# Alternating opening loads with decay work moved up, and queries on the shifted residual that take the first norm at eviction

## The chip, the cores and the metric

The kernel runs on one core of one Trainium2 chip. The metric is device time in microseconds (us); lower is better. Before the change three timed runs gave 2169.09, 2169.19 and 2169.28 us, a median of 2169.19 us.

## The reference

One inference step of a one-layer hybrid decoder in float32, for a prompt of 256 tokens and 8 samples of one token each (264 columns), D_MODEL = 2048:

```
proj = x @ w_in                        # 2048 x 16448: u | z | xBC | dt | gates
A = multiscale_pool(u) -> w_pool -> scale -> w_pool_br
xBC = silu(causal_conv(xBC, width 4))
dt = softplus(dt_raw + dt_bias);  a = -exp(a_log)
cum = cumsum(dt * a);  decay = exp(cum[l] - cum[s])      # 64 heads, 8 groups
y = chunked scan(x*dt, decay, B, C);  y = rmsnorm((y + d_skip*x) * silu(z))
out = (sigmoid(gp)*A + sigmoid(gs)*(y @ w_ssd_br)) @ w_out
x1 = LN(ALPHA*x + out; ln_mix)
x2 = LN(ALPHA*x1 + attention(x1 @ w_mq, memory 256 tokens, 4 heads) @ w_mo; ln_mem)
y  = LN(ALPHA*x2 + swiglu(x2); ln_ffn)
```

It also returns the new scan, convolution and pooling states and the memory keys and values.

## The kernel before, in words

**Layout.** Activations are feature-major: 16 tiles of 128 features by 264 columns. Each float32 operand is split in two fp32r parts, high (rounded) and low (the rest), and each product is three matmuls: high by high, high weight by low data, low weight by high data (`mm3`, L380 to L382). All large weights come as one stream of 688 units of 128x1024 floats (512 KB) through a ring of four slots. For each unit SyncE issues the load (L347), ScalarE makes `whi` (L849), VectorE makes `wlo` (L1357), and TensorE runs 24 matmuls of 264 columns on it. ScalarE may make unit n's high part only when TensorE has used unit n-4. `split(k)` in the ScalarE and VectorE programs stands for the next k units; all other work of these engines stands between the splits in an order written out by hand, and so do small products between TensorE's units (`between=`, `before=`). Each engine runs its own program in order and waits on semaphores.

**Opening.** SyncE loads the input `xT` in four chunks and the first weight units in the order x0 w0 x1 w1 x2 x3 w2 w3 (L351 on). GpSimd issues the small inputs: `dt_bias` and `a_log` (64 rows of 4 bytes each) at once, then `wdt`, `vecs`, `hist`, `ident`, `cmask` and `rc` after the last chunk of x has landed (L2113 on). `step_sizes` (L433 on) is the float32 product that gives dt for all heads; it waits for all small inputs. After it come weight blocks 1 and 2 (units 4 to 7 and 8 to 11), the other four tiles of the first group's convolution input. VectorE first computes the samples' convolution history (`chist`, L1414 on), then splits units 4 to 7, then takes up the dt chain (softplus), and stores its result (L1440, semaphore `dt_ready`). Three small steps of TensorE, `decays(0)` (transposes), `decays(1)` (cumulative sums) and `decays(2)` (transposes), stand after units 8, 10 and 11. VectorE copies their results at L1445 (`dA_tok`) and L1454 (`cum_sb`), with convolution blocks (L1390 to L1401) between. GpSimd then writes the sums to DRAM (L2126), writes the samples' step sizes (L2128), waits for both, reads the latter back (L2132), copies two state inputs to outputs from DRAM to DRAM (L2134, L2135), and only then reads the sums back, broadcast to 128 partitions (`cumbc`, L2145).

**Groups.** Eight groups follow; each has two z blocks and three blocks of the next group's input. In the second z block `head` (L489) runs two heads after each unit; it needs VectorE's masks `MM` (L1476), and the first of these needs `cumbc` (L1487). After the groups VectorE clears a buffer (L1614) once the output `tails` (L2159) has been stored.

**First norm and queries.** `project(0)` (the product with `w_out`) makes the residual sum, 8 output blocks of 4 units; VectorE adds it up (L1771, L1773), with the first tile's mean, the pivot, subtracted from all tiles. Two blocks of memory keys follow. Behind them the two query blocks read `xH`/`xL`, the split of the *normed and scaled* x1: VectorE multiplies by 1/sd and adds the mean term (L1854, L1855, `ln_scale`), ScalarE applies gain and bias (L1103, `ln_affine`) and writes `xH` (L1110), VectorE writes `xL` (L1859, `ln_low`), chunk by chunk of four tiles, with one weight split between chunks. TensorE's query units wait for these (`x_lo`). Then one block of values starts, and after its first unit `scores` (L761) needs all four heads' queries (`q_ready`).

The second norm is already handled another way. There the first three FFN pairs multiply the *unnormed* residual times the gain (`gain_high` L1216, `gain_low` L1937), with two more columns that hold gain and bias themselves, and VectorE corrects the result (`fix`, L1970 and L1972) with 1/sd, the mean and these two columns.

## Time and profile before

| | |
|---|---|
| median of the timed runs | 2169.19 us (2169.09 to 2169.28) |
| the profiled execution's own time | 2171.25 us |
| its span in the trace | 2169.7 us |
| TensorE busy | 98% of the span |
| VectorE / ScalarE / GpSimd busy | 68% / 52% / 7% |
| mean granted TensorE clock | 0.993 |

Busy shares are averages over the span. A wait is named by the instruction that waited and the one that released it. Times on a timeline are microseconds from the span's start. The profiled execution took 2.06 us more than the median of the timed runs.

### The profile page before, as it was taken

To read this page: it belongs to the slowest core of one execution; us is meant where nothing else is said; L and a number is where in the kernel's file an instruction comes from. 1 tells how busy PE (TensorE), PEld (TensorE's weight loads), DVE (VectorE), ACT (ScalarE), POOL (GpSimd) and SP (SyncE) were. 2 spreads that over 40 slices of the span, in tenths; PEclk is the share of its full clock that TensorE was granted. 3 is DMA by queue.
4 is the path that set the end of the run, shared out by engine and by line. 5 is a ranking of instruction groups with operands and counts; after the bars stand their busy time and mean duration, and the time that the engine had idled before them with its cause. 6 is when DMAs were issued, how large, how long until landed. Compare 5 with 4: busy or idle time off the path is not lost.

```text
span 2169.7 us, 47717 instructions
## 1 busy us (share of the span) xinstructions
PE 2123.1 (98%) x17436; PEld 2096.3 (97%) x17436; DVE 1472.4 (68%) x2354; ACT 1137.7 (52%) x1672; POOL 155.3 (7%) x287
## 2 busy tenths in 40 slices
PE   8899999999999999999999989999999999999997
PEld 8899999999999999999999988999999999999996
DVE  7688778888697988544446674886666666444445
ACT  5565665666555554434344454666666665433333
POOL 0100000000001333000000000001111110000000
PEclk9999999999999999999999999999999999999998
DMA  6545554555556998555555555458878887555552
GB/s 244 191 176 191 185 179 159 176 184 184 173 166 216 319 292 288 178 183 176 182 178 200 191 212 209 155 184 294 283 276 289 282 277 257 180 180 180 177 183 99
DMA packets 123618, 451.78 MB, mean 208 GB/s; under 512 B 15928, under 2 KB 16056, under 8 KB 121976
## 3 DMA queue, kind: packets, MB, share of 16 engines
q1 hardware_dynamic: 100800, 365.08, 48.2%
q0 software_dynamic: 22736, 85.53, 12.6%
q8 instruction: 60, 0.98, 0.2%
q14 instruction: 22, 0.18, 0.0%
HBM read 427.87 MB, written 23.99 MB: 208 GB/s over the span
## 4 chain that ended last, share of the span: by engine, by line
PE 89%; DVE 6%; ACT 2%; DMA 2%; issue 1%; POOL 0%; SPq 0%; DVEq 0%; ACTq 0%; POOLq 0%
PE G L380 25%; PE G L381 25%; PE G L382 24%; PE M L380 3%; PE M L381 3%; PE M L382 3%; DVE sb_wlo L1357 2%; PE M L489 1%; ACT sb_resid L1103 1%; ACT sb_whi L849 1%; PE M L499 1%; DMA sb_cumbc<-scr_cum 1%; DMA sb_resid<-in_xT 0%; DVE sb_resid L1640 0%; DMA sb_rc<-in_rc 0%
## 5 line engine op out<-in xcount | busy, mean ns | idle before, releaser
L1357 DVE TENSOR_TENSOR sb_wlo<-sb_raw,sb_whi 128x1024 fp32r<-128x1024 f32 x688 | 835.8, 1223 | 615.4 <-ACT sb_whi L849 614.6
L849 ACT ACTIVATE sb_whi<-sb_raw 128x1024 fp32r<-128x1024 f32 x688 | 721.3, 1057 | 743.1 <-PE G L382 616.7
L380 PE MATMUL G<-sb_xH,sb_whi 128*128 128x264 f32 (+1 forms) x3072 | 877.6, 286 | 6.4 <-DVE sb_wlo L1357 4.6
L382 PE MATMUL G<-sb_xH,sb_wlo 128*128 128x264 f32 (+1 forms) x3072 | 872.8, 284 | 0.0
L381 PE MATMUL G<-sb_xL,sb_whi 128*128 128x264 f32 (+1 forms) x3072 | 872.4, 284 | 0.0
L380 PEld LDWEIGHTS G<-sb_xH,sb_whi 128*128 128x128 f32 x3072 | 579.2, 189 | 13.3 <-issue 4.8
L381 PEld LDWEIGHTS G<-sb_xL,sb_whi 128*128 128x128 f32 x3072 | 579.0, 188 | 0.1
L382 PEld LDWEIGHTS G<-sb_xH,sb_wlo 128*128 128x128 f32 x3072 | 578.7, 188 | 0.0
L381 PE MATMUL G<-sb_hL,sb_whi 128*128 128x264 f32 x704 | 200.2, 284 | 0.0
L382 PE MATMUL G<-sb_hH,sb_wlo 128*128 128x264 f32 x704 | 199.8, 284 | 0.0
L380 PE MATMUL G<-sb_hH,sb_whi 128*128 128x264 f32 x704 | 199.3, 283 | 0.0
L381 PE MATMUL G<-sb_yL,sb_whi 128*128 128x264 f32 x512 | 145.8, 285 | 0.0
L380 PE MATMUL G<-sb_yH,sb_whi 128*128 128x264 f32 x512 | 145.6, 284 | 0.0
L382 PE MATMUL G<-sb_yH,sb_wlo 128*128 128x264 f32 x512 | 145.6, 284 | 0.0
L380 PE MATMUL M<-sb_xH,sb_whi 128*128 128x264 f32 (+1 forms) x448 | 131.4, 293 | 8.9 <-DVE sb_wlo L1357 8.3
L380 PEld LDWEIGHTS G<-sb_hH,sb_whi 128*128 128x128 f32 x704 | 132.4, 188 | 0.0
L382 PEld LDWEIGHTS G<-sb_hH,sb_wlo 128*128 128x128 f32 x704 | 132.4, 188 | 0.0
L381 PEld LDWEIGHTS G<-sb_hL,sb_whi 128*128 128x128 f32 x704 | 132.1, 188 | 0.0
L381 PE MATMUL M<-sb_xL,sb_whi 128*128 128x264 f32 (+1 forms) x448 | 129.1, 288 | 0.0
L382 PE MATMUL M<-sb_xH,sb_wlo 128*128 128x264 f32 (+1 forms) x448 | 129.0, 288 | 0.0
L380 PEld LDWEIGHTS M<-sb_xH,sb_whi 128*128 128x128 f32 x448 | 86.4, 193 | 10.6 <-issue 9.2
L380 PEld LDWEIGHTS G<-sb_yH,sb_whi 128*128 128x128 f32 x512 | 96.6, 189 | 0.0
(368 smaller groups left out, 2973.2 us busy)
## 6 DMA issues: line engine op xcount, KB each, us to landing
sb_raw<-in_wstream SPq DMA_DIRECT2D x688, 512.0 KB, 3.7
sb_st<-in_state_ssd POOLq DMA_DIRECT2D x32, 512.0 KB, 6.0
out_new_ssd_s<-sb_st POOLq DMA_DIRECT2D x32, 512.0 KB, 3.7
sb_tmp<-in_state_ssd POOLq DMA_DIRECT2D x34, 256.0 KB, 4.9
sb_cumbc<-scr_cum POOLq DMA_DIRECT2D x8, 1024.0 KB, 4.8
sb_resid<-in_state_ssd POOLq DMA_DIRECT2D x30, 256.0 KB, 4.4
sb_kc<-in_kc POOLq DMA_DIRECT2D x2, 2048.0 KB, 11.6
sb_vc<-in_vc POOLq DMA_DIRECT2D x2, 2048.0 KB, 10.7
```

The costliest lines, as they stand in the source:

```text
L380: pe.matmul(out, w, kH, start=start, stop=False)
L381: pe.matmul(out, w, kL, start=False, stop=False)
L382: return pe.matmul(out, wlo[:, slot, col:col + P], kH, start=False, stop=stop)
L489: pe.matmul(out, xdt[:, 0, h * 64:h * 64 + 64], MM[:, h % 3, 0:SEQ], start=True, stop=False)
L499: last = pe.matmul(M[2][:, j * P:j * P + P], xdt[:, b, j * P:j * P + P], Btok[:, b, :], start=b == 0, stop=b == 1)
L849: act.activation(whi[:, slot, :], raw[:, slot, :], ACT.Copy).then_inc(hi_ready, 1)
L1103: last = act.activation(resid[:, k, :], resid[:, k, :], ACT.Identity, scale=vcol(f"ln_{which}_g", k), bias=vcol(f"ln_{which}_b", k))
L1357: dve.tensor_tensor(wlo[:, slot, :], raw[:, slot, :], whi[:, slot, :].bitcast(F32), ALU.subtract)\
```

## The change

1. SyncE's opening order becomes x0 w0 x1 w1 x2 w2 x3 w3; ScalarE and VectorE take a split after each of the four chunks. The warm-up is 14 products instead of 16.
2. `dt_bias` and `a_log` travel as two more columns of `vecs`; their two loads go.
3. VectorE splits units 4 to 6 before it waits for the small inputs and unit 7 inside the dt chain; the first convolution block moves behind the dt chain, the others behind the copies. `decays(0)`, `(1)`, `(2)` move to after units 7, 8 and 9.
4. GpSimd writes the samples' steps first, then the sums, and reads `cumbc` back ahead of the rest. The two DRAM copies move behind the last group. `decc` is made in the last group.
5. Both query blocks multiply residual times gain, with 266 columns; `gain_high`/`gain_low` run inside `project(0)`; a `fix` and a ScalarE bias finish the queries. `ln_high` and `ln_low` of the first norm go; `ln_scale` and `ln_affine` stay, for the residual.

```diff
@@ sync @@
                     .then_inc(in_x[c], 16)
-                if c < 2:
-                    load(0, c)
-            load(0, 2)
-            load(0, 3)
+                load(0, c)
@@ tensor @@
-            block_units(xH, xL, KT, SETS[1])
-            block_units(xH, xL, KT, SETS[2], between=lambda q: decays({0: 0, 2: 1, 3: 2}[q]) if q != 1 else None)
+            block_units(xH, xL, KT, SETS[1], between=lambda q: decays(0) if q == 3 else None)
+            block_units(xH, xL, KT, SETS[2], between=lambda q: decays(q + 1) if q < 2 else None)
...
-                block_units(xH, xL, KT, SETS[3 - b], before=lambda q: pe.wait_ge(s["x_lo"], 4 + q + 1),
+                block_units(xH, xL, KT, SETS[3 - b], n=T + 2, before=lambda q: pe.wait_ge(s["gd_lo"], 4 * (q + 1)),
@@ scalar @@
             act.activation(S[:, 6, :], S[:, 5, :], ACT.Ln).then_inc(s["dt_ln"], 1)
-            silus(DESTS[0])
             split(1)
...
             raw_block(1)
+            silus(DESTS[0])
+            split(1)
             silus(DESTS[1])
-            split(4)
+            split(3)
...
             sqrt_table()
+            gain_columns_high(0)
             for b in range(8):
...
                 if b:
                     ln_squares(0, b - 1)
+                    gain_high(0, b - 1)
...
+            def query_columns(b):
+                finished(4)
+                act.activation(cols[:, b], PAIRS[3 - b][:, :, T:T + 2], ACT.Copy).then_inc(s["cols_ready"], 1)
+
             def queries(b):
-                finished(4)
                 for j in range(2):
-                    act.activation(qT[:, 2 * b + j, :], SETS[3 - b][j][:, 0:T], ACT.Copy).then_inc(s["q_ready"], 1)
+                    act.wait_ge(s["fixed"], 2 * b + j + 1)
+                    act.activation(qT[:, 2 * b + j, :], qT[:, 2 * b + j, :], ACT.Identity, bias=cols[:, b, j, 1:2])\
+                       .then_inc(s["q_ready"], 1)
...
             ln_squares(0, 7)
+            gain_high(0, 7)
             split(1)
             ln_mean(0)
             split(1)
             ln_sd(0)
-            split(1)
+            split(2)
+            keys(0)
+            split(2)
             ln_affine(0, 0)
-            ln_high(0, 0)
-            split(1)
-            keys(0)
-            for c in (1, 2, 3):
-                ln_affine(0, c)
-                ln_high(0, c)
-                split(1 if c < 3 else 2)
+            split(1)
+            ln_affine(0, 1)
+            split(1)
+            ln_affine(0, 2)
             keys(1)
-            split(4)
+            split(1)
+            ln_affine(0, 3)
+            split(3)
+            query_columns(0)
+            split(1)
             queries(0)
-            split(4)
+            split(3)
+            query_columns(1)
+            split(1)
             queries(1)
...
-            split(3)
+            split(2)
             act.wait_ge(s["smx_ready"], 1)
@@ vector @@
+            split(3)
             dve.wait_ge(in_misc, N_MISC * 16)
...
-            split(4)
             dve.wait_ge(s["dt_psum"], 1)
...
+            split(1)
             step(dve.tensor_scalar(pcol[:, 3:4], pcol[:, 2:3], -1.0, None, ALU.mult))
-            finished(4)
-            conv_block()
             dve.wait_ge(s["dt_exp"], 1)
...
-            split(3)
+            split(1)
             finished(4)
             conv_block()
+            split(1)
             dve.wait_ge(s["dA_tok_ps"], 1)
...
+            split(1)
+            dve.wait_ge(s["cum_ps"], 1)
+            dve.tensor_copy(S[:, 1, 0:SEQ], M[0][0:HEADS, 0:SEQ]).then_inc(s["cum_sb"], 1)
+            finished(4)
+            conv_block()
             dve.wait_ge(in_hpool, 16)
...
             def samples_base():
+                dve.tensor_copy(decc[:, :, :].rearrange("p (g b) i -> p g i b", g=GROUPS), ...)
...
                 ins.then_inc(s["xw_ready"], 1)
+                dve.wait_ge(s["dts_in"], 32)
...
                 if b >= 2:
                     add_squares(0, b - 1)
+                if b:
+                    gain_low(0, b - 1)
             add_squares(0, 7)
             fold(0)
+            gain_low(0, 7)
...
             split(2)
             ln_variance(0)
             split(1)
             ln_rstd(0)
-            ln_scale(0, 0)
...
-            split(2)
-            ln_low(0, 3)
             dve.memset(flat(masked[:, :, :, :, :].rearrange("p a g j c -> p (a g) (j c)")), 0.0).then_inc(s["zeros"], 1)
-            split(8)
-            t["done"].add(16)
+            split(1)
+            for c in range(4):
+                ln_scale(0, c)
+                split(1)
+            split(4)
+            t["done"].add(8)
+            fix(0, 0, 3, qT[:, 0:2, :])
+            split(4)
+            fix(0, 1, 2, qT[:, 2:4, :])
+            split(1)
@@ gpsimd @@
-            misc = ((pcol[:, 0:1], a["dt_bias"]), (pcol[:, 1:2], a["a_log"]), (flat(wdt[:, :, :]), a["wdt"]),
+            misc = ((flat(wdt[:, :, :]), a["wdt"]),
...
+            pool.wait_ge(s["pre_exp"], 1)
+            pool.dma_start(scr_dts, pxs[:, :]).then_inc(s["scr_out"], 16)
             pool.wait_ge(s["cum_sb"], 1)
             pool.dma_start(scr_cum, S[:, 1, 0:SEQ]).then_inc(s["scr_out"], 16)
...
+            cum_rows(0)
+            for half in range(2):
...                                   # the two reads into dts
+            group_rows(0)
+            with rounds(pool, GROUPS - 1, t, {}) as i:
+                cum_rows(i + 1)
+                group_rows(i + 1)
+            pool.dma_start(o["pass_conv"], a["state_conv"][:, 1:CONV_W - 1, :]).then_inc(s["outs"], 16)
+            pool.dma_start(o["pass_pool"], a["state_pool"][:, 1:POOL_HIST, :]).then_inc(s["outs"], 16)
             pool.wait_ge(s["conv_done"], CT)
```

## Rows read from the trace of the kernel before

**Rows 1.** The page: its span, and busy time (share) of each engine.

```profile
span 2169.7 us, 47717 instructions
PE 2123.1 (98%) x17436; PEld 2096.3 (97%) x17436; DVE 1472.4 (68%) x2354; ACT 1137.7 (52%) x1672; POOL 155.3 (7%) x287
```

**Rows 2.** Waits of TensorE: who waited for whom, us in total, times, longest.

```profile
PE M L380 <- DVE sb_wlo L1357: 8.3, 3, 4.8
PE M L489 <- DVE sb_MM L1476: 7.7, 2, 7.2
PE G L380 <- DVE sb_wlo L1357: 4.8, 5, 2.2
```

**Rows 3.** Windows: length, busy (instructions) by engine, PEclk, DMA share, GB/s.

```profile
23.90:29.40 5.50, 3.79 (x33) 2.21 (x33) 5.30 (x7) 2.77 (x5) 0.54 (x1) 1.00 0.25 65
55.60:106.60 51.00, 43.33 (x338) 40.58 (x337) 31.83 (x68) 27.04 (x37) 5.50 (x9) 0.93 0.55 192
132.10:173.00 40.90, 40.90 (x338) 39.03 (x337) 32.57 (x68) 24.48 (x34) 1.03 (x2) 1.00 0.46 159
1182.40:1194.40 12.00, 12.00 (x101) 12.00 (x100) 8.50 (x9) 5.72 (x6) 0.54 (x1) 1.00 0.48 158
1269.80:1302.70 32.90, 24.77 (x168) 24.43 (x168) 20.70 (x17) 16.68 (x24) 0.00 (x0) 0.84 0.44 144
1284.36:1291.19 6.83, 5.53 (x25) 5.56 (x26) 6.45 (x6) 3.28 (x5) 0.00 (x0) 0.50 0.48 154
```

**Rows 4.** DMA, first 25 us: GB/s in 40 slices; one issue with KB, us to landing.

```profile
GB/s 0 0 0 142 318 357 415 387 126 203 325 295 329 416 429 418 405 411 418 420 420 419 426 413 426 400 361 358 344 411 416 389 419 391 377 414 360 161 79 0
...
sb_pcol<-in_a_log POOLq DMA_DIRECT2D x1, 0.2 KB, 6.5
```

**Rows 5.** Timeline of ScalarE, opening: start, us, line, tiles, shapes, [idle before, releaser].

```profile
9.50 1.09 ACT L858 ACTIVATE sb_xH<-sb_resid 128x1056 fp32r<-128x1056 f32 x1 [2.71 <-DMA sb_resid<-in_xT]
```

**Rows 6.** Timeline of VectorE, 23 to 80 us.

```profile
23.93 0.88 DVE L1414 TENSOR_TENSOR sb_chist<-sb_hist,sb_vec 128x384 f32<-128x384 f32 x1 [5.75 <-DMA sb_rc<-in_rc]
...
28.12 4.63 DVE L1357 TENSOR_TENSOR sb_wlo<-sb_raw,sb_whi 128x1024 fp32r<-128x1024 f32 x4
...
33.71 0.74 DVE L1390 TENSOR_SCALAR sb_cacc<-sb_R,sb_vec 128x264 f32<-128x264 f32 x2
...
34.67 2.46 DVE L1401 SCALAR_TENSOR_TENSOR sb_cacc<-sb_R,sb_vec,sb_cacc 128x256 f32<-128x256 f32 x6
...
43.15 0.35 DVE L1440 TENSOR_SCALAR sb_S<-sb_S,sb_pcol 64x264 f32<-64x264 f32 x1
...
76.21 0.35 DVE L1487 TENSOR_SCALAR sb_E<-sb_cumbc,sb_ncum 128x256 f32<-128x256 f32 x1 [7.71 <-DMA sb_cumbc<-scr_cum]
```

**Rows 7.** Timeline of GpSimd, 40 to 80 us.

```profile
55.08 0.55 POOL L2126 DMA_DIRECT2D scr_cum<-sb_S  x1 [27.79 <-DVE sb_S L1454]
...
59.99 2.20 POOL L2132 DMA_DIRECT2D sb_dts<-scr_dts  x2 [3.83 <-DMA scr_dts<-sb_pxs]
...
63.30 0.59 POOL L2145 DMA_DIRECT2D sb_cumbc<-scr_cum  x1
```

**Rows 8.** Timeline of VectorE around the queries.

```profile
1257.06 1.26 DVE L1854 TENSOR_TENSOR sb_resid<-sb_resid,sb_lrstd 128x1056 f32<-128x1056 f32 x1
...
1288.20 1.76 DVE L1879 MEMSET sb_masked<- 128x2048 f32 x1 [0.38 <-issue]
```

**Rows 9.** Groups of VectorE, 1350 to 1480 us: count, busy us, mean ns, idle before.

```profile
L1937 DVE SCALAR_TENSOR_TENSOR sb_xL<-sb_resid,sb_vec,sb_xH 128x264 fp32r<-128x264 f32 x16 | 7.1, 485 | 0.3 <-ACT sb_xH L1216 0.3
```

**Rows 10.** Timeline of ScalarE at the end of the queries.

```profile
1308.00 1.06 ACT L849 ACTIVATE sb_whi<-sb_raw 128x1024 fp32r<-128x1024 f32 x1 [3.92 <-PE M L382]
1308.97 0.65 ACT L1142 ACTIVATE sb_qT<-M 128x264 f32<-128x264 f32 x2
```

**Rows 11.** Timelines of GpSimd and of VectorE behind the last group.

```profile
580.62 0.56 POOL L2159 DMA_DIRECT2D out_tails<-sb_tails  x1 [4.70 <-DMA out_new_ssd_p<-sb_resid]
...
596.95 0.11 DVE L1614 MEMSET sb_resid<- 128x60 f32 x1
```

More of the change, by code:

```diff
@@ L1964, in _ @@
             fold(1)
[L1966 to L1974 removed]
             def up_fixed(pair):
                 dve.wait_ge(s["h_hi"], START["h_hi"] + t["h"].now())
[L1979 removed]
+                fix(1, 1, pair, hf)
                 dve.wait_ge(s["sgm"], START["sgm"] + t["sg"].add(2))
@@ L2140, in alone, with cum_rows @@
                 pool.sem_inc(s["pool_past"], 1)
-            with rounds(pool, GROUPS, t, {}) as g:
+            def cum_rows(g):
                 alone(s["seg_ready"], g * HPG + START["seg_ready"])
```

145 lines of the change are left out of this document (66 added, 79 removed).

## The prediction

> **What bounds the kernel now.** I read the page first. TensorE is busy 98% of the span and no other engine above 68% [rows 1], so TensorE's instruction stream is the time, and the only thing to gain is its idle time and its slow time. Then the waits of TensorE: three releasers hold nearly all of it, the low weight parts in front of M (8.3 us in 3 waits) and of G (4.8 us in 5), and the head masks (7.7 us, one of them 7.2) [rows 2]. Windows over these places show what a wait really costs, since after a long one the granted clock drops too. A steady 12.0 us holds 98 stream matmuls, 0.1224 us each, 2.94 us per unit of 24 in the window from 1182.4 [rows 3]. In the query stage 168 matmuls should take 20.6 us and take 32.9, with a mean clock of 0.84; part of it, the 6.83 us from 1284.36, is at 0.50, the 1.2 GHz level, and holds 25 matmuls where 56 fit [rows 3]. The first group runs the same 338 instructions as the second in 51.0 us instead of 40.9 [rows 3]. Chains of waits and timelines then show what stands behind each wait.
>
> **The change part by part.** The sum is made against the profiled execution, 2171.25 us (span 2169.7), which is 2.06 above the median of the runs.
>
> *First group's masks: -10.1.* Before, the sums are ready at 54.8 (issue of their write 55.08), the read-back of the steps starts at 59.99, and the read of `cumbc` is issued at 63.30 behind two DRAM copies; VectorE gets it at 76.21, 12.9 later, having sat idle 7.7 [rows 6, 7]. Let D be the landing of the small inputs, 23.9 before [rows 6]. VectorE's dt chain runs from D to 43.5, 19.6 us without a break. In the changed order that stretch has three splits instead of five (1.14 each, a quarter of the 4.63 for four) and no convolution block (33.71 to 37.13, 3.4), but starts with 1.3 of waiting for ScalarE's high part of unit 6, which stands behind the same small inputs: 19.6 - 2.3 - 3.4 + 1.3 = 15.2, `dt_ready` at D+15.2. Then a split, the convolution block, a split and two copies (0.5): `dA_tok` at D+21.3. The third split of that kind and the copy of the sums follow, `cum_sb` about D+23.1, against D+30.9 before. Writing and waiting takes 4.9 (55.08 to 59.99) [rows 7]; the read at the worst price seen, 12.9, gives D+41. VectorE takes up the group only at about D+42.7 and TensorE wants the first mask at about D+48 (it got there at 72.1, D+48.2, before). So the masks are in time even at the worst price; what is late next is nothing on this path, and group one should run like group two: 51.0 - 40.9 = 10.1.
>
> *Opening: -2.1.* Three terms. (a) -2.5: the first chunk of x starts ScalarE at once, but the second reaches it at 9.50 after 2.7 idle [rows 5]. A chunk of 528 KB at the usual 415 GB/s takes 1.3, and the DMA rate between 5.0 and 8.1 us falls to 126 to 329 GB/s [rows 4]. In that time the two 64x4-byte loads are under way (the second lands 6.5 after its issue at 2.2) [rows 4]. By the missing bytes (0.5 MB) the engines lose 1.2 on average; the late chunk says 2.5 for the slowest. The DMA is then full until 23.9 [rows 4], so D is bounded by bytes, and the lost time should come off D: 1.2 to 2.5 if these loads are the cause, nothing if not, and +0.6 at worst, as x3 now stands behind w2 and the small inputs wait for x3. I take 2.5, since the wait on x and the late D agree on it: D = 21.4. The new order of chunks gives nothing by itself, as TensorE waits for D anyway. (b) -1.7: after the step-size product (3.8 busy of 5.5 [rows 3]) TensorE waits for unit 4 until VectorE has done `chist` (23.93 to 28.12) and one split [rows 6]; now units 4 and 5 are split before D. (c) +2.1: a new wait. TensorE ends the product at D+3.7, units 4 to 7 at D+15.4, `decays(0)` (on the mark with D+15.2) at D+16.1, unit 8 at D+19.0, and then stands in `decays(1)` for `dA_tok` until D+21.3: 2.3, less 0.2 that it waited there before. Behind it queues all of TensorE. Bounds: 0 if VectorE is quicker, 3.5 if it slips by a convolution tile.
>
> *Queries: -10.2.* Before, each chunk cost a chain of VectorE scaling twice (1.26 each [rows 8]), ScalarE's gain, its high part, a weight split and VectorE's low part, 7.9 us a round for a unit of 2.94. That is the 12.3 of idle and slow clock (32.9 - 20.6). The changed query units read parts made during `project(0)`. What is left on their path is VectorE's weights: after the reciprocal it has the memset (1.76, moved up [rows 8]) and then rounds of scale and split, 2.55 + 1.14 = 3.7 against TensorE's 2.94. I lay them out from 1257.9: low parts of query units 0 to 3 at 1267.9, 1271.6, 1275.3, 1276.4; TensorE wants them at 1269.5, 1272.5, 1275.4, 1278.4. Cost 0 to 0.5; I take 0. 266 columns instead of 264 on 192 matmuls: +0.2. New wait at `scores`: ScalarE has a split of the second next unit queued ahead of `queries(1)`, and that split may start only when TensorE has used the first values unit, the very point where `scores` stands. So TensorE waits one high part (1.06) and two 264-column operations (0.65) and hand-overs [rows 10]: +1.9. -12.3 + 0.2 + 1.9 = -10.2.
>
> *Cost taken as nothing.* `gain_high` and `gain_low` in `project(0)`: two operations each per 12 us block, on VectorE 2 x 0.485 less overlap = 0.9 [rows 9], where it is busy 8.5 of 12.0 [rows 3]; TensorE's ring of four units covers it. If that cover were gone, each block would lengthen by what VectorE exceeds 12.0. The DRAM copies behind the last group delay `tails`: issued 580.62, wanted at 596.95 [rows 11], 16.3 of room; the queue behind these same copies took 12.9 at its first use [rows 6, 7], so 0, with 3 as the upper end. `decc` in the last group is one 0.4 copy where VectorE has slack. The removed high and low parts free engines that bound nothing. The GpSimd queue: the steps' and sums' writes change places and both are waited for, 0.
>
> Sum: 10.1 + 2.1 + 10.2 = 22.4. 2171.25 - 22.4 = 2148.85; on the scale of the runs 2169.19 - 22.4 = **2146.8 us**.
>
> **A rule against the change.** Idle stretches of about 4.9 and 3.5 us in the query stage were followed by clock 0.50 (the last window of [rows 3]), the 2.2 us one in front of G was not [rows 2]. By this I price the new waits of 2.3 and 1.9 at their length alone.
> The Trainium skill's page "TensorE: Matmul & The Clock Gate", section "Why this matters for your kernels", warns that an idle gap between bursts of matmuls returns the array to 1.2 GHz. By that rule the new wait in `decays(1)`, with the small transposes just before it, could bring a slow stretch with it; a stretch like that of 6.83 us would cost 3.4 more and is part of R1 below.
> A second rule, "DMA: Bandwidth & Descriptors", section "Specifications": below 512 B a transfer is not at line rate, but a read-modify-write. It fits term (a); by the rate alone 512 bytes of load could not cost 2.5 us, and the sum without (a) would be 2149.3.
>
> **The rivals.**
> R1, *the new wait in the opening grows and takes the clock with it*. VectorE's work behind D is one queue, so every 0.1 it slips is waited for in `decays(1)`. From a wait of about 3.5 on the clock falls as in the query stage: 1.2 more wait and 3.4 of slow clock, and (a) comes to nothing: 2.5 + 1.2 + 3.4 = 7.1 less gained, 2153.9. For it: the whole chain is VectorE's, and D may not move. Against: the waits of 2.2 left the clock alone.
> R2, *the queries are late in a new place*. If low parts of query units 1 to 3 slip by 1 each and the wait at `scores` reaches 3.5, half clock follows (3.4): 3 + 1.6 + 3.4 = 8 less, 2154.8. For: 3.7 per round against 2.94. Against: the first has 1.6 of lead.
> R3, *the opening does not do what it says*: the slow DMA is not due to the two small loads, D stays at 23.9 or slips 0.6. 2149.3 to 2149.9. For: the rate is low in the first 3 us too [rows 4], with no small load there yet. It tells the cause, hardly the time.
> R4, *slower than before*: VectorE becomes the bound in `project(0)`. Eight blocks of 12.0 have 3.5 of room each [rows 3]; to eat the 22.4 each must grow by 2.8, so the pair of `gain_low` with its waits on ScalarE would have to cost 6.3, not 0.9. Then 2169 and above; at twice that excess 2191. For: it waits on ScalarE inside VectorE's queue, with splits behind it. Against: the same pair around 1384 shows only 0.3 of waiting in 16 [rows 9].
>
> **How the numbers follow.** Forecast as summed 0.63, own range 2143.5 to 2150; R3 0.17; R1 0.09; R2 0.08; R4 0.03. The range of 8 in 10 runs from 2142.5 (no wait in `decays`, clean `scores`) to 2153, which leaves out R4, most of R1 and R2. Faster by over 0.2% means under 2164.9 (0.2% is about what a measurement can tell): all but R4 and a little for several mishaps together, 0.95; within 0.2% 0.02; slower 0.03.
>
> **What would show it.** In the changed profile: ScalarE's second x chunk starts near 7 and the DMA rate has no dip from 5 to 8 (a); VectorE's first `chist` starts near 21.4; no wait for unit 4 (b); a wait of about 2.3 of the cumulative-sum matmul on `dttok` (c); `cumbc` used without an idle stretch of VectorE, no wait on `MM` over 1 us, the first group in 41 us at clock 1.00; query units at 2.94 each without an `xL` wait; one wait of about 1.9 of the score matmul on `qT`; no 0.50 window between 70 and 1350 us. Wrong would be: any half-clock window there, a block of `project(0)` over 12.1, or a wait near 600 us on the cleared buffer.

## The result, and where the time went

The changed kernel takes **2160.85 us** (median of 5 runs, 2157.87 to 2160.97) against 2169.28 for the kernel before on the same chip: a ratio of 0.9952, interval 0.9941 to 0.9963. In a second session (e9 below) it took 2157.48 (2156.35 to 2158.88) against 2169.67, a ratio of 0.9944, interval 0.993 to 0.9957. It is faster, as forecast, but by 8 to 12 us and not by 22.4, and it lies above the range that ended at 2153.0. There are two traces of it: trace 1 (profiled execution 2160.86 us) and trace 2 (e9, span 2154.8). The page of trace 1:

```profile
span 2159.3 us, 47732 instructions
PE 2123.6 (98%) x17432; PEld 2095.2 (97%) x17432; DVE 1477.4 (68%) x2374; ACT 1140.3 (53%) x1687; POOL 152.5 (7%) x285
```

TensorE's busy time is that of before within 0.5 us [rows 1]: the span fell by 10.4 us and its idle time (span less busy) from 46.6 to 35.7. Its time at clock 0.50 ahead of the tail did not fall at all: the clock records have 17.1 us of it in the trace of before and 17.1 in trace 1 (10.2 in trace 2). The waits of TensorE (engine, instruction, releaser: us in total, times, longest):

```profile
PE M L437 <- DMA sb_rc<-in_rc: 4.8, 1, 4.8
PE G L378 <- DVE sb_wlo L1372: 3.7, 3, 2.2
PE M L759 <- ACT sb_qT L1157: 2.0, 1, 2.0
PE G L726 <- ACT sb_Vn L1147: 1.9, 1, 1.9
PE M L378 <- DVE sb_wlo L1372: 1.2, 3, 0.4
PE M L487 <- DVE sb_MM L1493: 0.8, 1, 0.8
```

Against [rows 2], the 7.7 us on the masks are down to 0.8 and the 8.3 in front of M to 1.2. The expected wait for `qT` is there with 2.0. On top stands one that was not expected: 4.8 us in which the step-size products (L437) wait for the small inputs.

The places where TensorE's instructions start give the account. Each line is the length of a stretch between the same two instructions in the three traces:

| stretch, to the first ... | before | trace 1 | trace 2 | change 1 | change 2 | forecast |
|---|---|---|---|---|---|---|
| product of the z blocks | 55.61 | 57.56 | 55.77 | +1.95 | +0.16 | -2.1 |
| state product of the first group | 51.02 | 42.18 | 41.02 | -8.84 | -10.00 | -10.1 |
| key-stage statistics product | 1144.70 | 1146.16 | 1146.65 | +1.46 | +1.95 | 0 |
| score product | 59.28 | 50.91 | 49.54 | -8.37 | -9.74 | -10.2 |
| statistics product of the second norm | 78.74 | 82.14 | 81.48 | +3.40 | +2.74 | 0 |
| end of the span | 780.35 | 780.35 | 780.34 | 0 | 0 | 0 |

So the two large steps came almost whole. What is missing is 2.3 to 4.1 us in the opening and 4.7 to 4.9 in two stretches that were to stay as they were. The first row is mostly the landing of the small inputs, at 25.7 and 24.5 us instead of 23.9: behind it the z blocks come 31.9 us later in trace 1 and 31.3 in trace 2, against 31.7 before. Windows of trace 1 show what else there is (from:to, length, busy time and instructions by engine, PEclk, DMA share, GB/s):

```profile
23.52:30.35 6.83, 4.70 (x22) 2.66 (x24) 3.29 (x5) 2.77 (x5) 0.54 (x1) 0.50 0.41 148
57.56:99.74 42.18, 41.40 (x338) 39.30 (x337) 31.00 (x64) 27.36 (x37) 1.06 (x2) 1.00 0.62 183
617.44:620.86 3.42, 3.42 (x18) 3.42 (x17) 3.42 (x11) 0.43 (x1) 0.00 (x0) 0.50 0.86 299
1296.69:1300.11 3.42, 3.30 (x8) 2.67 (x9) 0.86 (x2) 1.84 (x4) 0.00 (x0) 0.50 0.67 218
1334.24:1337.65 3.41, 3.41 (x8) 2.31 (x8) 0.96 (x4) 0.38 (x1) 0.54 (x1) 0.50 0.58 160
```

A gap is counted here from the start of one TensorE instruction to the start of the next; the idle time that a line of waits gives is some 0.3 us less (2.0 for the gap of 2.30). Four stretches ran at 0.50, the 1.2 GHz level: at the step sizes, behind the unchanged 2.45 us gap near 616 us, at the scores behind the new wait, and at the last attention products behind an unchanged 2.13 us gap. The first is in the opening's row, the second in the third, the other two in the fifth. The trace before had none at the last two old gaps, but had its own at 76 and in the query stage [rows 3]. The same places in trace 2:

```profile
600.00:612.00 12.00, 10.73 (x86) 10.31 (x85) 12.00 (x45) 5.86 (x10) 0.00 (x0) 1.00 0.43 150
614.50:617.90 3.40, 3.08 (x25) 3.11 (x26) 3.40 (x4) 0.64 (x3) 0.00 (x0) 1.00 0.57 171
1292.98:1296.40 3.42, 3.42 (x17) 3.03 (x17) 2.19 (x5) 2.84 (x8) 0.00 (x0) 1.00 0.61 196
1329.77:1333.18 3.41, 2.43 (x8) 1.57 (x7) 0.85 (x2) 2.08 (x4) 0.00 (x0) 0.50 0.95 282
```

The gaps are the same (2.44, 2.30, 2.13 us), but behind the first two the clock stayed at 1.00: 17 instructions in the 3.42 us at the scores, where trace 1 has 8. The third fell again, for 6.83 us in all. The first window shows what trace 2 lost instead: 86 products in 12 us where 98 fit.

### The profile page after: what moved, and what is told of

Its sections match the earlier page's. It is cut to its first block, busy times and chain, and to the rows that moved or that the text cites. A ratio compares the mean times of both kernels' runs of the same rounds, so it can differ in the third digit from the quotient of the medians.

```text
span 2159.3 us, 47732 instructions
## 1 busy us (share of the span) xinstructions
PE 2123.6 (98%) x17432; PEld 2095.2 (97%) x17432; DVE 1477.4 (68%) x2374; ACT 1140.3 (53%) x1687; POOL 152.5 (7%) x285
## 4 chain that ended last, share of the span: by engine, by line
PE 90%; DVE 5%; DMA 2%; ACT 2%; issue 1%; POOL 0%; SPq 0%; DVEq 0%; ACTq 0%
PE G L378 25%; PE G L379 25%; PE G L380 25%; PE M L378 3%; PE M L379 3%; PE M L380 3%; DVE sb_wlo L1372 2%; DMA sb_raw<-in_wstream 1%; PE M L487 1%; PE M L497 1%; ACT sb_whi L847 1%; ACT sb_resid L1100 1%; DMA sb_rc<-in_rc 0%; DVE sb_resid L1656 0%; DMA sb_resid<-in_xT 0%
## 5 line engine op out<-in xcount | busy, mean ns | idle before, releaser
L379 PEld LDWEIGHTS G<-sb_yL,sb_whi 128*128 128x128 f32 x512 | 96.4, 188 | 0.0
## 6 DMA issues: line engine op xcount, KB each, us to landing
sb_vc<-in_vc POOLq DMA_DIRECT2D x2, 2048.0 KB, 10.2
```

Of the source, the lines that this page charges most:

```text
L379: pe.matmul(out, w, kL, start=False, stop=False)
```

## The experiments

Each has five timed runs or more (e15 four). "After" is the changed kernel; its 2160.85 us at the top comes from a session of its own ahead of these, its 2157.48 from the third job. The kernels of one job ran on one chip; the medians of the kernel before in the five jobs were 2169.67 to 2170.88, so differences of under 1.5 us between jobs are read from traces only. "Stretches" are the rows of the table above.

### First job: the opening, the two halves, the clock

**e1_hold**, after with

```diff
-            with sp.Fori(1, N_UNITS // RING) as i:
+            for k in range(RING):
+                if k == 2:
+                    sp.wait_ge(in_misc, N_MISC * 16)
+                load(RING, k)
+            with sp.Fori(2, N_UNITS // RING) as i:
```

> The changed kernel with one wait added on SyncE: the weight units from number 6 on are not issued until the six small inputs have landed. Theory A (shared engines): in the changed kernel the small inputs land at 25.66 us because three weight units of 512 KB (issued at 16.63, 17.93 and 19.17) run beside them; held back, the 1.58 MB have the DMA engines nearly alone from about 15 us on at some 400 GB/s and land at 19 to 21 us, before the first 96 products end at 20.5. The 5.13 us gap in front of the step sizes is then under 0.6 us, TensorE's clock stays at 1.00 there (the 32 step-size products take 3.4 us and not 5.7), block 1 starts near 24.2 instead of 31.67, and the time falls by 7.0 to 7.5 us from 2160.9 to about 2153.6; up to 1.5 us of it can be lost again at the decay products, if the tokens' decays, 14.8 us behind the step sizes in the changed kernel, are late. Theory B (the landing is set by the last issue and the queue's own latency, not by the weights beside them): the small inputs still land at 24.5 to 25.7 us and the time stays at 2160 to 2161.

2158.42 us (2157.15 to 2162.09), ratio 0.9948. The landing moved the way theory A said, though to 22.2 us and not to 19 to 21; the time did not follow. GB/s of the DMA in 40 slices of 12 to 24 us, first here, then of 12 to 26 us in trace 1:

```profile
GB/s 411 423 410 423 396 423 423 423 410 423 437 355 314 341 369 381 381 276 369 339 350 420 455 404 336 316 156 89 63 36 15 17 0 0 0 0 0 205 246 410
```

```profile
GB/s 389 445 433 410 398 433 433 421 386 398 339 363 375 391 370 321 382 411 429 402 373 403 427 423 370 430 388 379 411 401 394 398 413 429 399 395 345 211 94 47
```

With the weights held back the engines run empty at about 21 us and the step sizes start at 22.21; in trace 1 they stay full to 25 and the start is at 25.66. But then TensorE waits in a new place (its waits from 20 to 60 us in e1):

```profile
PE M L441 <- DMA sb_rc<-in_rc: 1.8, 1, 1.8
PE M L450 <- DVE sb_S L1457: 1.8, 1, 1.8
PE M L457 <- DVE sb_dttok L1464: 1.0, 1, 1.0
```

The transposes of the decays (L450) and the cumulative sum (L457) come before VectorE has them, and a half clock of 3.41 us follows at 40.2. The z blocks start at 56.33, no better than trace 2's 55.77.

**e2_opening_only**: the kernel before with points 1 to 4 of the change. **e3_queries_only**: the kernel before with point 5.

> The kernel before with the opening's part of the change alone: load order, the two columns in vec, the decay work moved up, GpSimd's order; the queries as before. If the account by offsets between the two traces is right, the first 1245 us are those of the changed kernel: the opening ends 2.0 us later than before (z starts at 57.6), the first group takes 42.2 us instead of 51.0, so the query stage begins 6.9 us earlier, 5.5 us if the 2.45 us gap near 616 us brings the half clock there. Then the query stage as before with its own slow stretches: 2162.3 to 2163.8 us. Rival (the opening part is worth the 12.2 us of the prediction and the loss lies in the queries): about 2157.

> The kernel before with the queries' part of the change alone: the gain split into the statistics' loop, queries on the shifted residual, the norm taken at the eviction; opening and first group as before (small inputs at 23.9, the half clock at 76 us). By the account of offsets the query stage gives 10.75 us up to the scores, loses 2.4 at the wait for qT, and up to 3.1 where the half clock follows that wait and the one for the values: 2161.0 (no half clock) to 2164.1 us (both). Rival (the queries are worth the 10.2 us of the prediction and only the opening went wrong): 2159.0.

e2: 2164.41 us (2160.83 to 2167.41, 10 runs), ratio 0.9972, interval 0.9963 to 0.9981; stretches 56.60, 40.90, 1146.77, 59.56, 78.76 us. e3: 2164.74 us (2159.62 to 2167.63, 11 runs), ratio 0.9975, interval 0.9966 to 0.9984; its trace (the quickest of its runs) has 54.56, 50.10, 1144.67, 49.49, 78.86. So the group is worth 10.1 us by itself and the queries 9.8 in the traces, and the two medians' gains of 6.0 and 5.7 add up to the whole change's 8.4 to 12.2. Both medians lie 0.6 above the range that was expected for them, far from the rivals (2157 and 2159.0). e3's median is 5.1 above its own trace; half clocks are part of that (mean clock 0.995 in the trace, 0.993 or 0.994 in eight of its eleven runs), how large a part is open. The trace of e3 has no half clock behind 83.4 us, and its fifth stretch stays at 78.9: the 3 us lost there in the two traces of after are the clock alone. The 42.2 that e2's expectation gave for the group was one execution's: it took 40.90.

**e4_busy**, after with products of ones by ones that nobody reads:

```diff
+            def busy(out, n):
+                for _ in range(n):
+                    pe.matmul(out[:, 0:P], ones[:, :], ones[:, :], start=True, stop=True)
...
+                busy(M[3], 22)                      # ahead of the wait for the small inputs
...
+                    if e.i == 5:
+                        busy(sets[0][0], 9)         # pooling, the gap at 616 us
...
+                busy(G[1][1], 10)                   # ahead of the wait for qT
...
+            busy(G[0][0], 9)                        # ahead of weighted(2)
```

> The changed kernel with TensorE kept at work in four of its gaps: 22 products of ones by ones ahead of the wait for the small inputs, 9 ahead of the sixth pooling block (gap at 616 us), 10 ahead of the wait for qT, 9 ahead of the last two attention products (gap at 1334). Their results are not used. Theory C (the gaps cost mostly by the half clock behind them): the four stretches at 0.50 (23.5, 617.4, 1296.7 and 1334.2 us) are at 1.00; step sizes 3.4 us instead of 5.7, the pooling block 1.4 us, the scores 1.4 and the last attention products 1.2 to 1.7 us shorter, 6.3 to 6.8 us in all: about 2154.4. Theory D (the clock falls for another reason than the idle time, or the extra products themselves draw a fall elsewhere): stretches at 0.50 remain and the time is 2160 or more.

2154.89 us (2153.95 to 2159.01), ratio 0.9932, interval 0.9918 to 0.9945: theory C, to half a microsecond in the median. That is 6.0 us below the result at the top, but 2.6 below e9, which is the same kernel as that result. The clock is 1.00 from 5.96 us to the tail of the span. Windows of e4, and one of its waits:

```profile
23.52:30.35 6.83, 5.88 (x54) 4.36 (x52) 2.19 (x3) 2.77 (x5) 0.54 (x1) 1.00 0.40 157
1296.61:1300.03 3.42, 3.42 (x19) 3.03 (x17) 2.23 (x5) 2.87 (x9) 0.00 (x0) 1.00 0.64 212
```

```profile
PE M L459 <- DVE sb_dttok L1470: 1.7, 1, 1.7
```

The first window has 54 products where trace 1 has 22 (some of them are the extra ones). The wait is the one that the prediction's term (c) had announced. In trace 1 the slow step-size products hide it. e4's own trace (2157.33 us) is only 3.5 us shorter than trace 1: it wins 1.4 and 3.3 in the two rows that the clock had lengthened, but its small inputs landed at 26.8 and its query stage is 1.6 longer.

### Second job: the small loads, and corrections

**e5_small_out**: the kernel before with only the two 64x4-byte loads gone (point 2).

> The kernel before with one thing of the opening changed: dt_bias and a_log come as two columns of vec and their two loads of 64 x 4 bytes are gone; the order of the other loads, the decay work and the queries are as before. Theory A (of the prediction's step (a), first half): the dip of the DMA to 185 to 233 GB/s between 5 and 8 us is caused by the two loads and goes, x and the first weights land some 1.5 to 2 us earlier, and the gaps in the first 96 products shrink. Theory B (rival R3: something else slows the DMA there): the dip stays. For the time: if the small inputs then share the engines with weight units that are issued earlier, as in the changed kernel, they land at 24 to 25.7 us instead of 23.93 and nothing is gained, 2169 to 2171.5; if the earlier landing of x is passed on to them, as the prediction had it, 2166.5 to 2167.5.

2170.22 us (2169.34 to 2172.42), ratio 1.0, interval 0.9991 to 1.0009. The DMA of e5 in the first 25 us, 40 slices:

```profile
GB/s 0 0 0 142 101 365 382 419 403 412 423 426 409 419 399 406 418 414 419 420 419 420 426 406 426 413 403 404 373 419 400 376 401 393 392 290 33 26 0 0
```

Between 5.0 and 8.1 us (slices 9 to 13) it has 403 to 426 where the kernel before has 126 to 329 [rows 4], and only the loads were taken out: theory A for the cause. e3, which keeps the two loads, has the dip too (167 to 358 GB/s in the same 3 us, but for its last slice). The time is the one given for inputs that gain nothing, but not for its reason: the step sizes start at 23.34, no later than before (23.95; 22.85 in e3, whose opening is the old one), and the median is unchanged.

**e6_swap**, after with

```diff
             query_columns(1)
-            split(1)
             queries(1)
+            split(1)
```

> The changed kernel with ScalarE's weight split moved from in front of the second pair of queries to behind it. Theory A (the wait for qT is that split, 1.05 us, and the half clock behind the gap): the gap ahead of the scores falls from 2.30 to 1.2 to 1.3 us, no stretch at 0.50 follows it, the 16 score products take 3.5 us instead of 4.9: 1.1 us in every execution and 1.4 more in those in which the clock fell there, about 2158.4 against 2160.9. Theory B (VectorE's fix of the queries sets the wait, not ScalarE's order): the gap stays at 2.0 us or more and the time at 2160.5 to 2161.

2153.76 us (2153.34 to 2155.69), ratio 0.9921, interval 0.9907 to 0.9934. The wait for `qT`, and the window behind it, at full clock:

```profile
PE M L759 <- ACT sb_qT L1157: 0.6, 1, 0.6
```

```profile
1293.55:1296.97 3.42, 3.42 (x17) 3.03 (x17) 2.72 (x6) 3.36 (x7) 0.00 (x0) 1.00 0.91 353
```

Theory A. The time fell further than it gave: 3.7 us against e9 and 7.1 against the result at the top; its trace accounts for 1.4 of gap and 1.4 of clock, the rest is that its executions had fewer half clocks elsewhere (mean clock 0.996 in all five, 0.992 to 0.995 in those of after). Why they had fewer is open.

**e7_hold_order**, e1 with the decay steps where the kernel before has them, and **e8_best**, all corrections so far together:

> The kernel e1_hold (weight units from number 6 on issued when the small inputs have landed) with TensorE's decay products back where the kernel before has them: behind the first, third and fourth unit of the third block. In e1_hold TensorE came to them 17.5 us behind the landing, before the decays were ready: waits of 1.8 and 1.0 us and a half clock from 40.2. Theory A (the opening is now bound by that chain, and later places hide it): no wait over 0.5 us between 26 and 52 us, z blocks start at 51 to 52 us instead of 55.5, masks still in time: 3.5 us less than e1_hold, about 2155. Theory B (the chain comes back behind: cumulative decays 4 us later, so the masks of the first group wait, as 7.7 us in the kernel before): a gap of 2 us or more ahead of the first group's first head, and no gain on e1_hold, 2158 or more.

> All corrections on the changed kernel together: e7_hold_order, the weight split behind the second pair of queries (e6_swap), and extra products of ones by ones that fill the gaps (8 ahead of the wait for the small inputs, 9 at 616 us, 4 ahead of the scores, 9 ahead of the last two attention products). Worked out from the changed kernel's profiled 2160.9: opening -6.0, half clock at 617 -1.4, scores -1.1 and -1.4, attention products -1.7: 2149.3, range 2147.5 to 2152. If the gains were each other's (the same clock windows counted twice), the sum would stay above 2153.

e7: 2160.3 us (2158.5 to 2162.1), ratio 0.9951; theory B's outcome, by another way. Its z blocks wait for a weight; the wait, and VectorE's timeline (start, us, line, tiles, [idle before, releaser]):

```profile
PE G L382 <- DVE sb_wlo L1376: 3.3, 1, 3.3
```

```profile
50.42 0.42 DVE L1467 COPY sb_S<-M 64x256 f32<-64x256 f32 x1 [3.00 <-PE M L460]
```

VectorE stands 3.00 us in front of its copy of the sums, with a convolution block and the weights queued behind it. e8: 2155.2 us (2154.44 to 2155.68), ratio 0.9927: above its range, and no better than e6 alone. Its trace has e7's stall, 3.3 us in front of the z blocks at 56.23, and a half clock of 3.41 us right behind it.

### Third job: the same kernel again, and VectorE's order

**e9_after_again** is after, unchanged; its results stand at the top. **e10_swap_busy** is e6 with 16, 9, 3 and 9 extra products in the gaps. **e11_dve_order** is e1 with

```diff
-            block_units(xH, xL, KT, SETS[1], between=lambda q: decays(0) if q == 3 else None)
-            block_units(xH, xL, KT, SETS[2], between=lambda q: decays(q + 1) if q < 2 else None)
+            block_units(xH, xL, KT, SETS[1])
+            block_units(xH, xL, KT, SETS[2], between=lambda q: decays(q) if q < 3 else None)
@@ vector @@
-            finished(4)
-            conv_block()
-            split(1)
             dve.wait_ge(s["dA_tok_ps"], 1)
             dve.tensor_copy(flat(dAtok[:, :, :]), M[1][:, 0:2 * HEADS]).then_inc(s["dA_tok"], 1)
             dve.tensor_copy(flat(dttok[:, :, :]), M[1][:, P:P + 2 * HEADS]).then_inc(s["dA_tok"], 1)
-            split(1)
+            finished(4)
+            conv_block()
+            split(2)
```

and **e12_best2** is e11 with e6's order and 8, 9, 3 and 9 extra products.

> The changed kernel itself once more, so that its spread between executions stands beside that of the others on one chip, and so that a second trace shows which of its stretches are the kernel's and which one execution's. Theory A (each gap over 2 us, at about 25, 615, 1296 and 1334 us, brings the half clock in some executions and not in others): the times spread by several us, in steps of about 1.5, with a median of 2158 to 2161.5, and this trace has the same four gaps with another set of stretches at 0.50 behind them. Theory B (they are fixed to the program): the same four stretches as before and times within 0.5 us of each other.

> e6_swap (weight split behind the second pair of queries) with extra products of ones by ones in the gaps: 16 ahead of the wait for the small inputs, 9 at 616 us, 3 ahead of the scores, 9 ahead of the last two attention products. No stretch at 0.50 before the end of the span. From e6_swap's profiled 2155.69: the half clock at 25.8 (-1.5) and at 1329.7 (-1.7) go: 2152.5; over its median of 2153.76 only what is left of such stretches in it, so 2151.5 to 2153.5 as the median. If the extra products cost as much as they save: 2153.8 or more.

> e1_hold with the decay work arranged for VectorE, which is busy for 11.7 of the 12 us from 34 to 46 there and in the changed kernel: its copies of the transposed decays stand ahead of the first convolution and not behind it, and TensorE's three decay steps behind the first, second and third unit of the third block. Theory A (with the small inputs early, the opening waits on the order of VectorE's queue): no wait of over 0.5 us at the decay products, z blocks at 51.5 to 53 us (55.5 in e1_hold, 57.56 in the changed kernel), 2.5 to 4 us less than e1_hold's 2158.4: about 2155. Theory B (VectorE's amount of work and not its order is the bound: 28.3 us of it between the landing and the z blocks): z blocks stay at 54.5 us or later and the time at 2157.5 or more.

> e11_dve_order with e6_swap's order on ScalarE and extra products in the gaps (8, 9, 3, 9 as in e10_swap_busy). If e11's theory A holds, the opening's 3 to 5 us add to e10_swap_busy's time: 2147 to 2149.5. If its theory B holds: 2151 to 2153, as e10_swap_busy.

e9: theory A, the same gaps with another set of stretches at 0.50, though the median is 0.5 below its range. e10: 2153.55 us (2151.99 to 2153.89), ratio 0.9921, interval 0.9908 to 0.9935. Its trace has no half clock where e6's has two of 3.41 us, and yet the medians are equal; whether the extra products cost what they save or the two sessions differ is open. e11: 2158.24 us (2157.07 to 2159.7), ratio 0.9946; e12: 2154.51 us (2153.72 to 2155.08), ratio 0.9927, above both of its ranges. In e11 the z blocks start at 53.85, where theory A wanted them, 2.5 us before e1, and yet the time is theory B's. The first group gives it back. In turn the waits for masks in e11, windows, and two DMA issues from 54 to 66 us (KB each, median us to landing):

```profile
PE M L491 <- DVE sb_MM L1496: 2.0, 2, 1.3
```

```profile
53.85:98.31 44.46, 42.47 (x336) 40.00 (x337) 33.38 (x68) 27.13 (x37) 3.26 (x5) 1.00 0.65 196
54.00:66.00 12.00, 12.00 (x100) 11.90 (x101) 8.31 (x19) 6.34 (x10) 2.06 (x2) 1.00 0.97 247
```

```profile
sb_raw<-in_wstream SPq DMA_DIRECT2D x5, 512.0 KB, 10.0
sb_dts<-scr_dts POOLq DMA_DIRECT2D x2, 128.0 KB, 9.7
```

From 54 to 66 us VectorE is busy 8.3 of 12 and ScalarE 6.3, but the DMA engines 0.97. A weight unit takes 10.0 us to land there, beside `cumbc` and two loads of `dts` that nobody reads before 89.3 us. So neither of e11's theories names the cause.

### Fourth job: the loads of dts

**e13_late_dts** is after, **e14_dve_late** e11, **e15_best3** e12 and **e16_swap_late** e10, each with `dts` moved:

```diff
             cum_rows(0)
-            for half in range(2):
-                src = scr_dts.rearrange("(t h) k -> h t k", h=2)[half:half + 1]
-                pool.dma_start(dts[64 * half:64 * half + 64, :, :], src.to_broadcast([64, YT, 2 * NSAMP]))\
-                    .then_inc(s["dts_in"], 16)
             group_rows(0)
```

and the same two loads behind the first group's stores of B and C in `group_rows`.

> The changed kernel with the two loads of dts (the step sizes copied to all partitions) issued at about 71 us, behind the first group's stores of B and C, instead of at 52 to 56 us beside cumbc; VectorE reads them at 90.7 us. Theory A (the DMA engines bound the stretch from 54 to 66 us): they are 0.96 to 1.08 busy there at 172 to 290 GB/s, and two weight units land as late as 65.8 and 67.0 us; without dts they land 1.5 us or more earlier, and the gap that follows at 80 to 83 us (1.06 in one trace, none in the other) stays away. Since TensorE waits little there in this kernel, the time falls by at most 1: 2156.5 to 2158.5. Theory B (VectorE's work is the bound there): landings earlier, nothing else moves.

> e11_dve_order (small inputs early, decay work in VectorE's order) with the loads of dts at 71 us as in e13. In e11 the z blocks began at 53.85, 2.5 us before e1_hold, and all of it was gone at 81 us: gaps of 0.99 at 71.30 and 1.56 at 81.39 behind weight units that landed at 62.3 and 65.6. Theory A (the DMA between 54 and 66 took the gain): these gaps fall under 0.5 us each and the first group ends 2 to 2.5 us earlier than in e11: 2155.5 to 2156.5 against 2158.24. Theory B (VectorE's amount of work, or ScalarE's, takes it): the gaps stay and so does the time, 2157.5 or more.

> e12_best2 (early small inputs, decay work in VectorE's order, weight split behind the second pair of queries, extra products in the gaps) with the loads of dts at 71 us. By theory A of e14 2.5 us less than e12's 2154.5: 2151.5 to 2152.5. By its theory B 2154 or more.

> e10_swap_busy (the changed kernel with the weight split behind the second pair of queries and the gaps filled) with the loads of dts at 71 us, and the small inputs and decay work as the changed kernel has them. By theory A of e13 up to 1 us less than e10's 2153.55: 2152.5 to 2153.5. If the opening's reordering in e15 is worth anything once the DMA is freed, e15 is 1 us or more below this one.

e14: 2154.9 us (2154.16 to 2155.91), ratio 0.9928, interval 0.9914 to 0.9941, 3.3 below e11. Its windows and the landing of its weights:

```profile
53.23:94.65 41.42, 41.42 (x337) 39.42 (x338) 33.30 (x68) 27.15 (x37) 3.62 (x5) 1.00 0.66 210
54.00:66.00 12.00, 12.00 (x101) 11.90 (x101) 10.52 (x27) 9.08 (x15) 0.00 (x0) 1.00 0.81 305
```

```profile
sb_raw<-in_wstream SPq DMA_DIRECT2D x5, 512.0 KB, 5.9
```

Weights land in 5.9 us, the first group takes 41.42 instead of 44.46, and VectorE does more work in the window, not less. Theory A: the DMA took the gain, and it is 0.6 below the range given. e13: 2157.59 us (2153.73 to 2158.84), ratio 0.9938, equal to e9: where the opening is late anyway, freeing the DMA gives nothing. e15: **2150.71 us** (2150.09 to 2152.68), ratio 0.9913, interval 0.9897 to 0.9928, 0.8 below its range; e16: 2152.97 us (2152.18 to 2154.92), ratio 0.9919, interval 0.9905 to 0.9932. With the DMA freed, the early small inputs and VectorE's order are worth 2.3 us between the medians of these two and 2.7 between e14 and e13, though the single runs of either pair overlap; without it they were worth nothing (e12 against e10). e16's trace has one half clock, of 3.41 us at 48.5, behind the wait of 1.8 us for `dttok`, which was not filled. e15 beats both kernels and is the fastest here; its span is 2148.5.

### Fifth job: the DRAM copies

**e17_copies_late** is after, **e18_best4** e15, with `pass_conv` and `pass_pool` behind the store of `utail` (664 us) instead of behind the last group (574 us).

> The changed kernel with the two DRAM-to-DRAM copies (pass_conv 384 KB, pass_pool 896 KB) issued at about 664 us, behind the store of utail, instead of at 574 to 576 us behind the last group. Theory A (the copies' new place costs): from the first group's state product to the key statistics the kernel before and e3 take 1144.7 us, every kernel with the copies at 574 takes 1144.8 to 1146.9, part of it half clock and part waits for weights at 603 and 609 us; with the copies at 664 this stretch is 1144.7 us, plus 1.4 if the half clock follows the 2.44 us gap at 616: 0 to 1 us less in the median than the changed kernel's 2157.5. Theory B (the copies are harmless, the gaps at 603 and 609 have another cause): gaps of 0.6 to 1.25 us stay there and the stretch takes over 1145.2 us without a half clock.

> e15_best3 with the two DRAM copies at about 664 us. By theory A of e17 the stretch behind the first group falls from 1145.3 to 1144.7 us or less (the 616 us gap is filled here): 2149.5 to 2150.4 against e15's 2150.7. By theory B no change, 2150.5 to 2151.

e17: 2157.75 us (2155.43 to 2162.56), ratio 0.995; e18: 2151.37 us (2150.42 to 2152.14), ratio 0.9914. ScalarE's waits for weights from 575 to 612 us, first trace 2 of after, then e17:

```profile
ACT sb_whi L847 <- DMA sb_raw<-in_wstream: 3.7, 1, 3.7
```

```profile
ACT sb_whi L847 <- DMA sb_raw<-in_wstream: 2.0, 1, 2.0
```

TensorE's gaps of 1.25 and 0.59 us at 603 and 609 are gone. One trace shows little, as trace 1 has neither gap with the copies at 574. Over all runs it is clearer: of the 15 traces with the copies there, 13 have a gap of 0.57 to 1.27 us between 600 and 613 us, and none of the five without (before, e3, e5, e17, e18). So theory A names their cause. But the stretch is 1145.35 where 1144.7 was expected (in e18 1145.73, against 1145.31 in e15), the time is unchanged, and e18 lies above both of its ranges. A gap at 684 grows from 0.54 to 1.11 (in e18 at 683, from 0.44 to 1.53); that the copies make it is not shown, as e8 and e12 have 1.25 and 1.49 there with the copies at 574.

## Why the prediction missed, step by step

**First group's masks: right.** -10.1 forecast, -8.84 and -10.00 in the two traces, -10.1 in e2. The chain behind the landing D of the small inputs came out as laid out: in trace 1 `dt_ready` at D+14.8 (D+15.2 forecast), `dA_tok` at D+21.0 (D+21.3), the sums at D+23.2 (D+23.1), the read of `cumbc` 4.2 behind their write (4.9), VectorE at the first masks at D+43.7 (D+42.7). Trace 1's missing 1.2 is its wait of 0.8 on the masks (a gap of 1.06), behind weights that landed at 65.8 and 67.0 us.

**Opening: the step that failed most.** Forecast -2.1, measured +1.95 and +0.16.
(a) The two small loads do slow the DMA, as e5 shows, so the cause that rival R3 doubted stands, and the second chunk of x starts ScalarE at 7.76 instead of 9.50. What failed is the next sentence, "the lost time should come off D". It took the bytes ahead of the small inputs as fixed. But weights are issued as TensorE frees the ring: with the first 96 products ended 2.3 us earlier, units 6 to 9 went out at 14.1 to 19.2 us, where the kernel before sent only 6 and 7 (17.1 and 18.4), and D went from 23.9 to 25.7 (24.5 in trace 2), not to 21.4. e1 holds these units back, and the start is at 22.2. The last small input, issued at 16.3, 15.9 and 15.8 us in before, trace 1 and e1, shows it (KB, us to landing):

```profile
sb_rc<-in_rc POOLq DMA_DIRECT2D x1, 32.0 KB, 7.6
sb_rc<-in_rc POOLq DMA_DIRECT2D x1, 32.0 KB, 9.7
sb_rc<-in_rc POOLq DMA_DIRECT2D x1, 32.0 KB, 6.4
```

It is not one execution's: the step sizes start at 24.5 to 26.8 us in all nine traces with the new opening order, and at 21.6 to 22.5 in all eight in which the units are held back.
The Trainium skill's page "DMA: Bandwidth & Descriptors", section "Issuing engines are not separate DMA queues", says that transfers started from different engines run on the same 16 DMA engines and interleave. By that rule the faster weight stream had to take its share from the small inputs; the trace agrees, with 321 to 445 GB/s in all from 12 to 24 us, 9.7 us instead of 7.6 for the last small input, and D 1.7 later.
(b) Right in its cause: block 1 starts at 31.67, as soon as the step sizes are done. But these ran at 0.50 behind the 4.8 us wait, 2.3 us slower.
(c) It came where the step sizes ran at full clock: 1.7 us on `dttok` in e4, and in e1 1.8 on the dt chain's result and 1.0 on `dttok`. In trace 1 the slow step sizes covered it. That (b) and (c) together came out near the forecast (31.9 and 31.3 us from D to the z blocks, 32.1 by the sum) is luck in trace 1: 2.3 us of slow clock stand where (c) was to be.
Even with D at 22.2 the forecast would not have come true. The z blocks would have started at 56.3 (e1), or at 53.9 with VectorE reordered (e11), and the DMA would have taken it back by 81 us. That bound, 0.97 busy from 54 to 66 us, was nowhere in the prediction, which had moved `cumbc` and `dts` into that stretch and costed them by their own landing only.

**Queries: right, with the small terms too low.** -10.2 forecast; -9.8 in e3's trace, -9.74 and -8.37 in those of after. The wait at `scores` is 2.0 (1.9 forecast), from the named cause, which e6 removes. Query units were to cost "0 to 0.5" in VectorE's weights; in trace 1 there are three gaps of 0.66 to 0.69, some 1.6 us in all, and in e3 one of 0.53. Rounds of 3.7 against 2.94 were seen; their lead was over-counted.

**The clock: the price that was wrong.** "By this I price the new waits of 2.3 and 1.9 at their length alone" rested on one old gap of 2.2 us after which the clock had stayed up. Traces 1 and 2 show that the same gap brings a half clock in one execution and none in another: 2.45 us at 616 (yes, no), 2.30 at the scores (yes, no), 2.13 at 1334 (yes, yes), and in the trace before the old two of them not at all. A fall cost 1.4 to 2.7 us. That is the third and fifth rows of the account in trace 1, 4.9 us, and the fifth in trace 2. e4 takes them all away by keeping TensorE at work, for 2.6 to 6.0 us in the median, by which session of after it is set against.
The Trainium skill's page "TensorE: Matmul & The Clock Gate", section "Why this matters for your kernels", warns of idle gaps between bursts of matmuls, but of longer ones than these. By that rule the new waits of 2.3 and 1.9 us were harmless unless they grew, and the prediction left this condition out. The traces go further than the rule, with 0.50 behind gaps of 2.13, 2.30 and 2.45 us, and they decide.
R1 and R2 had this mechanism, but only from waits of 3.5 us on, and only at new waits. What came is a piece of both at shorter ones, and at old gaps that no rival named.

**Taken as nothing.** `gain_high`, `gain_low` in the projection: right, e3's 1144.67 us for the third stretch equal the 1144.70 before, so R4 falls. The DRAM copies (0, upper end 3): no gap in trace 1, two gaps that together stand 1.6 us over the usual pitch in trace 2. The upper end held by luck, as it was the price of a late `tails`: VectorE does not wait for the cleared buffer in either trace, and what came late were weight units.

**The sum.** Trace 1 is 10.4 shorter in its span against 22.4: +4.1 opening, +1.2 group, +1.5 behind it, +1.8 queries, +3.4 behind the scores = 12.0.

## What to carry to other kernels

A landing time is not a chain of its own: when something upstream becomes faster, the stream that fills the same DMA engines starts earlier too, so ask of each transfer what will now run beside it, and of each window how full the DMA is. Gains in series can each measure zero until the last bound behind them goes (e1, e11 and e13 gave nothing alone; together they gave 2.7 us, and 2.3 with the gaps filled). And an idle gap of about 2 us or more of TensorE is to be priced with a chance of a half clock behind it, old gaps included, as a shift of the schedule or another execution can bring it; a few dummy products in the gap or a swapped queue entry took it away here.

## What the runs showed of the hardware

- The clock at an unchanged gap is not fixed by the program: at gaps of 2.13 to 2.45 us it fell to 0.50 for 3.41 or 6.83 us in some executions and stayed at 1.00 in others; e11 has all three gaps and no fall. In the seven traces with extra products no fall follows a filled gap; e8 and e16 have one each behind a wait that was not filled (3.3 and 1.8 us). The ten executions of after, in two sessions, spread over 4.6 us.
- While two loads of 64 x 4 bytes are under way, the DMA moves 126 to 329 GB/s for 3 us [rows 4]; without them (e5) it moves 403 to 426.
- Full engines need not move many bytes: from 54 to 66 us the DMA is 0.97 busy at 247 GB/s with the loads of `dts` (e11) and 0.81 busy at 305 GB/s without (e14).
- A weight unit of 512 KB lands in 3.9 us by the page's median, in 10.0 beside the broadcast reads of `cumbc` and `dts`, and in 5.9 beside `cumbc` alone.
